# A two-layer hybrid decoder step on one core: y stored in four parts, products of ones ahead of the first tile, a norm's moment moved ahead of a weight split, full-size gated products first, and half of the natural cache pages loaded from another queue

## The chip, the cores and the metric

One NeuronCore of a Trainium2 chip runs the whole program. The metric is the device time of one execution in microseconds (us). For the kernel before it is 1236.15 us, the median of three runs (1232.76 to 1238.52).

Engines are named as the profile names them. PE is the matmul engine, with PEld its weight loads. DVE, ACT and POOL are the vector, scalar and GpSimd engines, and SP is the engine that only issues DMAs and waits. A name with a q at its end (SPq, PEq) is that engine's instruction queue.

## The reference

A prompt of 256 tokens and 8 single-token samples share the weights of 2 layers (model width 1024). In each layer

- `h = rmsnorm(x)`, and `h @ w_in` is cut into the inputs of three mixers;
- mixer 1 is latent attention: the prompt attends to itself, and each sample attends to 2048 cached tokens, kept as 16 pages of 128 tokens of a latent (256 wide) and a rotary key (32 wide), found through a page table;
- mixer 2 is gated linear attention (GLA) with a chunk of 64 tokens: `o = att @ v + q_dec @ S`, with a state S carried from chunk to chunk and a mask on `att`;
- mixer 3 is a pooling mixer;
- then `x += mix @ w_out`, cross-attention to a memory of 256 tokens, and a squared-ReLU MLP of width 4096.

The outputs are y of both groups (`x` after the last layer), the new caches and states.

## The kernel before

Tokens lie along the free axis (264 columns: 256 of the prompt, 8 of the samples) and features along the 128 partitions, as `xT[128, 8, 264]`. All weights come as units of 1 MB (128 x 2048 float32) through a ring of four slots. For each unit ACT rounds a high part into a second buffer (`split_units`), DVE subtracts it to get the low part (`split_unit`, L797), and PE makes three products per block of 128 features (`split_product`, L1504): high by high, high by low, low by high. One tile of output is 24 such products, a unit holds two tiles, and a tile goes to one of four PSUM banks that DVE empties. Five engine programs are written out by hand, each in its own order, and meet through semaphores. DVE's `step` waits for its own instruction, `tell` raises a semaphore, and `wait` waits for one.

**Start of layer 0** (DVE from L875). The first unit is split in halves, x is split into a high and a low part, the squares of x that ACT makes are summed (`x_sum`, L820), PE multiplies the sum by a matrix of ones (`mean_x`), and `norm_x` makes the moment from it (L834), tells ACT, which makes a logarithm and an exponential (`power`), and refines the root (`newton`, L789 to L791). Only then can DVE empty a bank (L905), which multiplies by the root. A `split_unit` stands ahead of `norm_x`. PE makes the two tiles of unit 0, the first of unit 1, then `mean_x`, then the second of unit 1; the next tile needs a bank back. PE's program begins with a wait for POOL's first memset, which fills `ones` (L383).

**Keys of the eight samples** (`keys(b)` on PE, ACT and DVE, b = 0 to 7). Each page is in the cache twice: transposed (`latT`, for the scores) and natural (`lat`, for the rotary keys and the values). PE goes through eight pairs of pages (`pair`, L1513, 8 matmul instructions for a pair); ACT squares each result and DVE sums it. After pair 3 ACT waits for all natural pages of b and copies their rotary part (`krN`, and its squares). After pair 5 PE turns `krN` (L1838) and makes the values of sample b - 1 (`values`, L1799), after which DVE tells `lat_used`. The rest of the layer's mixers (GLA, the prompt's attention) is cut into parts that `fill(b, n)` puts behind single pairs by the table `PLACES`. PE's parts 8 and 9 are `gla_out`, four chunks each: a full product `S` by `q_dec` of 128 x 128 weights and 64 columns (L1618, for chunks 1 to 3) and two products on a quarter of the array (L1621), chunk by chunk.

SP issues the transposed pages (L344): for sample b, pages 2n and 2n + 1 as soon as PE is through pair n of sample b - 1, so they come a whole sample ahead. In the last sample it also loads the memory (L347), behind page 7. POOL issues all 16 natural pages of b (L398) when `lat_used` gives back the buffer (two buffers, b odd or even), and then takes the maximum of sample b - 1 over the partitions (`partition_all_reduce`, L449). At the end of the keys SP waits for the natural pages of the last sample (L352) before it loads the next weights.

**The end.** In the last `ff2`, DVE adds tiles k = 0 to 7 into `xT` (`add_to_x`, L850), in twos, and tells `x_part` for each. After the last it tells `x_new`, and SP stores all of y with one DMA (L363) and waits for it.

Of the kernel before, what the change touches and what calls it, by code (L numbers as in the profile page):

```python
# [16 lines left out]
KD = D // P  # L17
TP, B = 256, 8
T = TP + B
# [100 lines left out]
POOL_STEPS = 20  # L120


def decoder(nc, units, xt, memt, pages, table, gains, mats, consts, gstate, pstate, pstate_nat,
            o_y, o_lat, o_kr, o_glap, o_glas, o_u, o_pool, o_mk, o_mv, gvs):
    ctx = ExitStack()
    with ctx:
# [157 lines left out]
        lat_in = [sem(f"lat_in{s}") for s in range(2)]  # L284
        half_in, x_in = sem("half_in"), [sem(f"x_in{a}") for a in range(2)]
# [14 lines left out]
        def _(sp):  # L300
            at = Counts(sems, SIGNALS)
            for l in range(DEPTH):
# [34 lines left out]
                sp.sem_inc(passed["sp"], 1)  # L337
                for b in range(B):
                    at_page = page_numbers(mybir.EngineType.SP, b * PAGES)
                    for pg in range(PAGES):  # L340
                        src = pages[bass.ds(at_page[pg] * DEPTH + l, 1), :, :].rearrange("a p n -> p (a n)")
                        if pg % 2 == 0:
                            sp.wait_ge(sems["pair_ready"], at["pair_ready"].free())
                        sp.dma_start(latT[:, pg, :], src[:, 0:256]).then_inc(lt_in[pg // 4], 16)  # L344
                        if b == B - 1 and pg == 7:
                            sp.wait_ge(sems["soft_t"], l + 1)
                            sp.dma_start(mg[:, :, 0:NM], memt).then_inc(mg_in, 16)  # L347
# [3 lines left out]
                sp.wait_ge(lat_in[(B - 1) % 2], 16 * PAGES * (l * (B // 2) + (B - 1) // 2 + 1))  # L351
# [10 lines left out]
            sp.wait_ge(sems["x_new"], 3 * DEPTH + 1)  # L362
            sp.dma_start(o_y, xT[:, :, :]).then_inc(y_out, 16)  # L363
            sp.wait_ge(y_out, 16)

        @block.gpsimd
        def _(pool):
# [24 lines left out]
            for l in range(DEPTH):  # L392
# [58 lines left out]
                for b in range(1, B):  # L451
                    at_page = page_numbers(mybir.EngineType.Pool, b * PAGES)
                    wait_ge(sems["lat_used"], at["lat_used"].free())
                    load(at_page, b % 2, range(PAGES))
                    maximum()
# [14 lines left out]
        def _(act):  # L470
# [57 lines left out]
            for l in range(DEPTH):  # L528
# [79 lines left out]
                def keys(b, mem=False):  # L608

                    for pair in range(PAGES // 2):  # L610
# [29 lines left out]
                        if pair == 3:  # L640

                            if b == 0:
                                act.wait_ge(gvs_out, 16 * (l + 1))
                            act.wait_ge(lat_in[b % 2], 16 * PAGES * (l * (B // 2) + b // 2 + 1))
                            f(krN[:, :, :], lat[:, b % 2, :, 256:288], ACT.Copy)
                            f(krQ[:, :, :], lat[:, b % 2, :, 256:288], ACT.Square).then_inc(sems["kr_sq"], 1)
# [99 lines left out]
        def _(dve):  # L746
# [84 lines left out]
            def norm_x():  # L831

                wait("mean_ready")
                step(v.tensor_scalar(m[:, 0:T], ps[:, 4, 0:T], 1 / D, EPS, ALU.mult, ALU.add))  # L834
                refine(P, T, rB[:, :])
# [38 lines left out]
            for l in range(DEPTH):  # L874
                if l == 0:  # L875
# [12 lines left out]
                    split_unit(hi_in)  # L888
                norm_x()
# [552 lines left out]
        def _(pe):  # L1442
# [105 lines left out]
            pe.wait_ge(pool_step, 1)  # L1548
            pe.sem_inc(sems["unit_used"], SLOTS)
            pe.sem_inc(sems["pair_ready"], PAGES // 2)  # L1550
            for l in range(DEPTH):
# [61 lines left out]
                def gla_out(gla_t, k):  # L1613

                    for c in range(4):
                        o = k * TP + 64 * c
                        if c:
                            mm(gla_t[:, o:o + 64], S[:, c - 1, P * k:P * k + P], gates[:, L_QD, 64 * c:64 * c + 64], start=True, stop=True)  # L1618
                        for j in range(2):
                            h = 2 * k + j  # L1620
                            ins = mm(gla_t[64 * j:64 * j + 64, o:o + 64], gvn[0:64, c, 64 * h:64 * h + 64], att[0:64, c, 64 * h:64 * h + 64],  # L1621
                                     start=c == 0, stop=True, skip_group_check=True)
# [168 lines left out]
                def values(b):  # L1791

                    wait("dec_exp")
                    pe.wait_ge(lat_in[b % 2], 16 * PAGES * (l * (B // 2) + b // 2 + 1))
# [365 lines left out]
```

## Time and profile before

| | |
|---|---|
| median of three runs | 1236.15 us (1232.76 to 1238.52) |
| the profiled execution | 1237.98 us |
| its span, first to last instruction | 1235.8 us |
| mean granted TensorE clock | 0.984 |
| PE busy | 1194.3 us (97%) |
| DVE busy | 795.0 us (64%) |
| ACT busy | 507.2 us (41%) |
| POOL busy | 199.1 us (16%) |
| DMA | 248.28 MB, mean 201 GB/s |

The durations below are those of the profiled execution, and 2.18 us of its time (1237.98 - 1235.8) lie outside the span. Matmuls are pipelined: their durations overlap, and what one costs is the distance from one start to the next. A float32 product counts as two instructions. A row of the timeline reads: start, duration, engine, line, operation, output<-inputs, size, count, and in brackets how long the engine was idle before it and what ended that.

### The profile page before, as it was taken

Reading aid. Unit: us, or ns where it says so; the run is one execution under the profiler, and the core shown is the slowest. Engines: PE = TensorE matmul, PEld = TensorE weight load, DVE = VectorE, ACT = ScalarE, POOL = GpSimd, SP = SyncE. Lnnn points to the kernel's source line nnn. Section 1 sums busy time; section 2 is a strip of 40 time slices with the busy share of each in tenths; the row PEclk is TensorE's granted clock in tenths of the full one; section 3 lists DMA queues with packets and bytes.
Section 4 is the critical chain, followed back from the end, with each engine's and each line's share of the span. In section 5 each row is a group of like instructions: output and inputs, shape, how many; then the busy total and the mean of one; then the engine's idle time right before and its main releaser. Section 6 shows DMA issues by size and latency. Waiting matters only on the chain.

```text
span 1235.8 us, 23860 instructions
## 1 busy us (share of the span) xinstructions
PE 1194.3 (97%) x9164; PEld 1080.2 (87%) x9164; DVE 795.0 (64%) x1343; ACT 507.2 (41%) x923; POOL 199.1 (16%) x342
## 2 busy tenths in 40 slices
PE   6999999989999999999999999999999989999998
PEld 6977877879997899999999777777998969999998
DVE  6577676686755776654455857766767567766441
ACT  5232433354442555544332324244344344655331
POOL 2262432510000000000014632343000000000000
PEclk9899999999999999999998999999999999999999
DMA  9534765754579545445474556567445983555452
GB/s 368 200 94 149 228 187 170 243 187 142 217 297 363 193 167 193 174 174 199 174 255 154 181 158 180 168 204 248 172 150 203 362 353 137 174 189 182 175 189 81
DMA packets 76623, 248.28 MB, mean 201 GB/s; under 512 B 11440, under 2 KB 46592, under 8 KB 56416
## 3 DMA queue, kind: packets, MB, share of 16 engines
q1 hardware_dynamic: 61120, 195.13, 44.5%
q0 software_dynamic: 13424, 45.47, 11.4%
q10 hardware_dynamic: 1968, 6.18, 1.3%
q8 instruction: 73, 1.20, 0.4%
q14 instruction: 38, 0.31, 0.1%
HBM read 239.50 MB, written 7.46 MB: 200 GB/s over the span
## 4 chain that ended last, share of the span: by engine, by line
PE 77%; DVE 9%; DMA 4%; ACT 3%; issue 3%; PEld 2%; POOLq 0%; DVEq 0%; POOL 0%; SPq 0%; PEldq 0%; ACTq 0%
PE ps L1504 49%; PE ps L1513 19%; DMA ring<-in_units 4%; DVE ring_r L797 2%; PE ps L1799 2%; PEld ps L1504 2%; PE ps L1962 1%; DVE ssn L1141 1%; DVE xg_r L813 1%; DVE rB L820 1%; ACT big_r L477 1%; DMA big<-in_pages 1%; ACT qkA L477 1%; ACT xg L477 1%; PE ps L1838 0%
## 5 line engine op out<-in xcount | busy, mean ns | idle before, releaser
L1513 PE MATMUL ps<-wuq_b,latT 128*128 128x260 f32 x1024 | 248.8, 394 | 2.9 <-ACT sc L477 2.9
L1504 PE MATMUL ps<-qkA_r,ring_r 128*128 128x264 f32 x864 | 248.6, 288 | 0.0
L1513 PEld LDWEIGHTS ps<-wuq_b,latT 128*128 128x128 f32 x1024 | 193.4, 194 | 47.4 <-issue 13.3
L398 POOL DMA_DIRECT2D big<-in_pages x256 | 138.7, 542 | 210.4 <-DVEq L761 180.2
L1504 PEld LDWEIGHTS ps<-qkA_r,ring_r 128*128 128x128 f32 x864 | 166.2, 192 | 0.0
L1504 PE MATMUL ps<-big_r,ring_r 128*128 128x264 f32 x512 | 145.5, 284 | 0.0
L797 DVE TENSOR_TENSOR ring_r<-ring,latT_r 128x2048 fp32r<-128x2048 f32 x41 | 94.0, 2292 | 58.6 <-ACT latT_r L477 57.8
L477 ACT ACTIVATE latT_r<-ring 128x2048 fp32r<-128x2048 f32 (+1 forms) x43 | 80.6, 1875 | 103.1 <-DMA ring<-in_units 103.1
L1504 PE MATMUL ps<-xg_r,latT_r 128*128 128x264 f32 (+1 forms) x384 | 110.3, 287 | 0.0
L477 ACT ACTIVATE qkA<-ps 128x512 f32<-128x512 f32 x86 | 51.0, 594 | 140.1 <-PE ps L1513 139.8
L1504 PE MATMUL ps<-qkA_r,latT_r 128*128 128x264 f32 x320 | 93.7, 293 | 9.7 <-DVE xg_r L813 9.4
L1504 PE MATMUL ps<-area_r,latT_r 128*128 128x264 f32 (+1 forms) x352 | 101.0, 287 | 0.0
L1504 PEld LDWEIGHTS ps<-big_r,ring_r 128*128 128x128 f32 x512 | 96.2, 188 | 0.0
L1141 DVE TENSOR_REDUCE ssn<-qkA 128x8 f32<-128x512 f32 x86 | 59.0, 686 | 50.9 <-ACT qkA L477 46.1
L797 DVE TENSOR_TENSOR ring_r<-ring,big_r 128x2048 fp32r<-128x2048 f32 x30 | 72.8, 2426 | 17.9 <-ACT big_r L477 16.4
L477 ACT ACTIVATE big_r<-ring 128x2048 fp32r<-128x2048 f32 x30 | 56.9, 1910 | 54.8 <-DMA ring<-in_units 54.8
L1504 PEld LDWEIGHTS ps<-xg_r,latT_r 128*128 128x128 f32 x384 | 73.6, 192 | 0.1
L1504 PE MATMUL ps<-qkB_r,ring_r 128*128 128x264 f32 x256 | 73.6, 288 | 0.0
L1504 PE MATMUL ps<-big_r,latT_r 128*128 128x264 f32 x256 | 72.3, 282 | 0.0
L1504 PEld LDWEIGHTS ps<-qkA_r,latT_r 128*128 128x128 f32 x320 | 61.4, 192 | 10.8 <-DVE ring_r L878 8.3
L1504 PEld LDWEIGHTS ps<-area_r,latT_r 128*128 128x128 f32 x352 | 67.0, 190 | 0.1
L1504 PE MATMUL ps<-qkA_r,qkB_r 128*128 128x264 f32 x224 | 64.3, 287 | 2.3 <-DVE area L905 2.0
(378 smaller groups left out, 2818.1 us busy)
## 6 DMA issues: line engine op xcount, KB each, us to landing
ring<-in_units SPq DMA_DIRECT2D x133, 1024.0 KB, 4.8
big<-in_pages POOLq DMA_DIRECT2D x256, 144.0 KB, 3.3
latT<-in_pages SPq DMA_DIRECT2D x256, 128.0 KB, 2.8
big<-in_units SPq DMA_DIRECT2D x12, 1024.0 KB, 10.1
mat<-in_mats POOLq DMA_DIRECT2D x2, 2048.0 KB, 12.1
mat<-in_units SPq DMA_DIRECT2D x4, 1024.0 KB, 7.9
xg<-in_memt SPq DMA_DIRECT2D x2, 1024.0 KB, 6.2
out_mk<-latT ACTq DMA_DIRECT2D x2, 1024.0 KB, 4.2
```

The source lines that it names most:

```text
L398: pool.dma_start(lat[:, s, pg, :], pages[bass.ds(at_page[pg] * DEPTH + l, 1), :, 256:544] .rearrange("a p n -> p (a n)")).then_inc(lat_in[ ...
L477: return nc.scalar.activation(out, in_, func, **kw)
L797: v.tensor_tensor(ring_r[:, s, :], ring[:, s, :], his[s].bitcast(FP32), ALU.subtract).then_inc(sems["unit_lo"], 1)
L813: v.scalar_tensor_tensor(xg_r[:, k, :], xT[:, k, :], gain[:, g + k:g + k + 1], hi_x[:, k, :].bitcast(FP32), ALU.mult, ALU.subtract).then_i ...
L820: step(v.tensor_tensor(rB[:, :], x_sqs[0] if k == 1 else rB[:, :], x_sqs[k % 4], ALU.add))
L1141: v.tensor_reduce(ssn[:, s, 2 * n:2 * n + 2, :], psq[(at["pair_sq"].n - 1) % 3].rearrange("p (g c) -> p g c", c=64), AXX, ALU.add).then_in ...
L1504: ins = mm(out, a(i, k), b(j, k), start=first and k + n == 0, stop=last and k == KD - 1 and n == 2)
L1513: ins = mm(out, a, b, start=i == 0, stop=i == len(pairs) - 1)
L1799: ins = mm(t[q:q + 32, 0:256], pr[:, pg, PR0 - H * b:PR0 - H * b + B * H], lat[:, b % 2, pg, 0:256], start=pg < 4, stop=pg >= PAGES - 4 + ...
L1962: ins = mm(t[32 * h:32 * h + 32, 0:NM], hot[:, c, b * H + h, :], u[:, h, c, :], start=b + c == 0, stop=b + c == B)
```

## The change

1. y: SP stores two of the eight blocks of `xT` at a time, each when DVE has told `x_part` for them. There are four DMAs of 264 KB in place of one of 1056 KB.
2. Ones: PE multiplies `ones` by `ones` 14 times, into a bank that is not in use yet, ahead of its first tile.
3. Norm: in layer 0, DVE makes the moment and tells ACT before the `split_unit` that stood ahead of `norm_x`, and refines the root after it.
4. GLA: in each half of `gla_out` the three full products come first, then the eight products on quarters of the array.
5. Natural pages: for samples 1 to 7, POOL issues pages 0 to 7, and SP pages 8 to 15: 8 to 11 behind its transposed page 13 and a wait for `lat_used`, 12 to 15 behind page 15. They count on a semaphore of their own, for which ACT (after pair 3), PE (in `values`) and SP (at the end of the keys) wait too, each with one more semaphore instruction.

```diff
@@ -118,6 +118,20 @@
 
 
 POOL_STEPS = 20
+
+
+def natural_by_pool(l, b):
+
+    first, half = 16 * PAGES, 8 * PAGES
+    layer = first + half * (B // 2 - 1) if b % 2 == 0 else half * (B // 2)
+    return l * layer + (first if b % 2 == 0 else half) + half * (b // 2)
+
+
+def natural_by_sp(l, b):
+
+    uses = B // 2 - 1 if b % 2 == 0 else B // 2
+    return 8 * PAGES * (l * uses + (b // 2 if b % 2 == 0 else b // 2 + 1))
+
 
 
 def decoder(nc, units, xt, memt, pages, table, gains, mats, consts, gstate, pstate, pstate_nat,
@@ -282,6 +296,7 @@
         mat_in = [sem(f"mat_in{s}") for s in range(2)]
         lt_in = [sem(f"lt_in{g}") for g in range(4)]
         lat_in = [sem(f"lat_in{s}") for s in range(2)]
+        lat2_in = [sem(f"lat2_in{s}") for s in range(2)]
         half_in, x_in = sem("half_in"), [sem(f"x_in{a}") for a in range(2)]
         STORES = 7
         once_in, con_in, layer_in, mg_in = (sem(n) for n in ("once_in", "con_in", "layer_in", "mg_in"))
@@ -335,6 +350,7 @@
                 sp.sem_inc(unit_in[IN_TILES % SLOTS], 16)
                 sp.wait_ge(tab_in, 16)
                 sp.sem_inc(passed["sp"], 1)
+                at["lat_used"].free()
                 for b in range(B):
                     at_page = page_numbers(mybir.EngineType.SP, b * PAGES)
                     for pg in range(PAGES):
@@ -342,13 +358,21 @@
                         if pg % 2 == 0:
                             sp.wait_ge(sems["pair_ready"], at["pair_ready"].free())
                         sp.dma_start(latT[:, pg, :], src[:, 0:256]).then_inc(lt_in[pg // 4], 16)
+                        if b and pg in (13, 15):
+                            if pg == 13:
+                                sp.wait_ge(sems["lat_used"], at["lat_used"].free())
+                            for pn in range(8, 12) if pg == 13 else range(12, PAGES):
+                                sp.dma_start(lat[:, b % 2, pn, :], pages[bass.ds(at_page[pn] * DEPTH + l, 1), :, 256:544]
+                                             .rearrange("a p n -> p (a n)")).then_inc(lat2_in[b % 2], 16)
                         if b == B - 1 and pg == 7:
                             sp.wait_ge(sems["soft_t"], l + 1)
                             sp.dma_start(mg[:, :, 0:NM], memt).then_inc(mg_in, 16)
                 sp.wait_ge(sems["mix_heads"], l + 1)
                 sp.wait_ge(stored, 16 * (STORES * l + 5))
                 sp.sem_inc(passed["sp"], 1)
-                sp.wait_ge(lat_in[(B - 1) % 2], 16 * PAGES * (l * (B // 2) + (B - 1) // 2 + 1))
+                sp.wait_ge(lat_in[(B - 1) % 2], natural_by_pool(l, B - 1))
+                sp.sem_inc(passed["sp"], 1)
+                sp.wait_ge(lat2_in[(B - 1) % 2], natural_by_sp(l, B - 1))
                 sp.sem_inc(passed["sp"], 1)
                 before_xk = U_IN + U_MK + U_MV + U_OUT + U_XQ
                 load_units(before_xk - U_IN, U_IN)
@@ -359,9 +383,10 @@
                 load_memory(1, before_xk + U_XK)
                 load_units(U_XO + U_FF1 + U_FF2, before_xk + U_XK + U_XV)
                 at["wide_used"].next(SLOTS + 2)
-            sp.wait_ge(sems["x_new"], 3 * DEPTH + 1)
-            sp.dma_start(o_y, xT[:, :, :]).then_inc(y_out, 16)
-            sp.wait_ge(y_out, 16)
+            for k in range(0, KD, 2):
+                sp.wait_ge(sems["x_part"], 3 * KD * DEPTH + k + 2)
+                sp.dma_start(o_y[:, k:k + 2, :], xT[:, k:k + 2, :]).then_inc(y_out, 16)
+            sp.wait_ge(y_out, 16 * (KD // 2))
 
         @block.gpsimd
         def _(pool):
@@ -451,7 +476,7 @@
                 for b in range(1, B):
                     at_page = page_numbers(mybir.EngineType.Pool, b * PAGES)
                     wait_ge(sems["lat_used"], at["lat_used"].free())
-                    load(at_page, b % 2, range(PAGES))
+                    load(at_page, b % 2, range(PAGES // 2))
                     maximum()
                 maximum()
 
@@ -641,7 +666,10 @@
 
                             if b == 0:
                                 act.wait_ge(gvs_out, 16 * (l + 1))
-                            act.wait_ge(lat_in[b % 2], 16 * PAGES * (l * (B // 2) + b // 2 + 1))
+                            act.wait_ge(lat_in[b % 2], natural_by_pool(l, b))
+                            if b:
+                                act.wait_ge(lat2_in[b % 2], natural_by_sp(l, b))
+                                act.sem_inc(passed["act"], 1)
                             f(krN[:, :, :], lat[:, b % 2, :, 256:288], ACT.Copy)
                             f(krQ[:, :, :], lat[:, b % 2, :, 256:288], ACT.Square).then_inc(sems["kr_sq"], 1)
                         fill(b, pair)
@@ -828,11 +856,14 @@
                     x_low(k, g)
                     x_sum(k)
 
-            def norm_x():
+            def norm_x(his=None):
 
                 wait("mean_ready")
                 step(v.tensor_scalar(m[:, 0:T], ps[:, 4, 0:T], 1 / D, EPS, ALU.mult, ALU.add))
-                refine(P, T, rB[:, :])
+                tell("moment")
+                if his:
+                    split_unit(his)
+                newton(P, T, rB[:, :])
 
             def head_scales(out, x, g, cols):
 
@@ -885,8 +916,9 @@
                     split_unit(hi_in)
                     for k in range(KD):
                         x_sum(k)
-                    split_unit(hi_in)
-                norm_x()
+                    norm_x(hi_in)
+                else:
+                    norm_x()
 
 
                 def key_queries(b):
@@ -1546,6 +1578,8 @@
                         between(i)
 
             pe.wait_ge(pool_step, 1)
+            for _ in range(14):
+                mm(ps[:, 7, 0:P], ones[:, :], ones[:, :], start=True, stop=True)
             pe.sem_inc(sems["unit_used"], SLOTS)
             pe.sem_inc(sems["pair_ready"], PAGES // 2)
             for l in range(DEPTH):
@@ -1612,14 +1646,16 @@
 
                 def gla_out(gla_t, k):
 
+                    for c in range(1, 4):
+                        o = k * TP + 64 * c
+                        mm(gla_t[:, o:o + 64], S[:, c - 1, P * k:P * k + P], gates[:, L_QD, 64 * c:64 * c + 64], start=c == 1, stop=False,
+                           skip_group_check=True)
                     for c in range(4):
                         o = k * TP + 64 * c
-                        if c:
-                            mm(gla_t[:, o:o + 64], S[:, c - 1, P * k:P * k + P], gates[:, L_QD, 64 * c:64 * c + 64], start=True, stop=True)
                         for j in range(2):
                             h = 2 * k + j
                             ins = mm(gla_t[64 * j:64 * j + 64, o:o + 64], gvn[0:64, c, 64 * h:64 * h + 64], att[0:64, c, 64 * h:64 * h + 64],
-                                     start=c == 0, stop=True, skip_group_check=True)
+                                     start=False, stop=True, skip_group_check=True)
                     return ins
 
                 def local(a):
@@ -1791,7 +1827,10 @@
                 def values(b):
 
                     wait("dec_exp")
-                    pe.wait_ge(lat_in[b % 2], 16 * PAGES * (l * (B // 2) + b // 2 + 1))
+                    pe.wait_ge(lat_in[b % 2], natural_by_pool(l, b))
+                    if b:
+                        pe.sem_inc(passed["pe"], 1)
+                        pe.wait_ge(lat2_in[b % 2], natural_by_sp(l, b))
                     t = bank()
                     pe.sem_inc(passed["pe"], 1)
                     for pg in range(PAGES):
```

## Rows read from the trace of the kernel before

**Rows 1.** Page, part 1: busy time, share of the span and instructions by engine.
```profile
PE 1194.3 (97%) x9164; PEld 1080.2 (87%) x9164; DVE 795.0 (64%) x1343; ACT 507.2 (41%) x923; POOL 199.1 (16%) x342
```

**Rows 2.** Page, part 4: the chain that ended last, share of the span by engine.
```profile
PE 77%; DVE 9%; DMA 4%; ACT 3%; issue 3%; PEld 2%; POOLq 0%; DVEq 0%; POOL 0%; SPq 0%; PEldq 0%; ACTq 0%
```

**Rows 3.** Timeline of the start of layer 0, PE, DVE and POOL.
```profile
0.86 0.20 POOL L383 MEMSET ones<- 128x128 f32 x1 [0.29 <-POOLq L2133]
8.66 0.42 PE L1504 MATMUL ps<-xg_r,latT_r 128*128 128x264 f32 x1
8.88 0.42 PE L1504 MATMUL ps<-qkA_r,ring_r 128*128 128x264 f32 x1
16.85 3.33 DVE L820 TENSOR_TENSOR rB<-rB,y 128x264 f32<-128x264 f32 x6
20.39 0.71 PE L1513 MATMUL ps<-rB,ones 128*128 128x264 f32 x2 [0.34 <-DVEq L761]
20.42 2.29 DVE L797 TENSOR_TENSOR ring_r<-ring,qkB_r 128x2048 fp32r<-128x2048 f32 x1 [0.24 <-ACT qkB_r L477]
24.06 0.43 DVE L789 SCALAR_TENSOR_TENSOR area<-y 128x264 f32<-128x264 f32 x1 [1.00 <-ACT y L477]
26.05 0.36 PE L1504 MATMUL ps<-qkA_r,qkB_r 128*128 128x264 f32 x1 [2.02 <-DVE area L905]
```

**Rows 4.** Timeline of PE: a piece of gla_out in sample 0, and small products in sample 6.
```profile
107.67 0.33 PE L1621 MATMUL ps<-ring 64*64 64x64 f32 x4
107.93 0.43 PE L1618 MATMUL ps<-sq,ring 128*128 128x64 f32 x2
108.29 0.33 PE L1621 MATMUL ps<-ring 64*64 64x64 f32 x4
218.22 1.85 PE L1513 MATMUL ps<-qbs,qkB 128*128 128x16 f32 x16
219.92 2.00 PE L1513 MATMUL ps<-wuq_b,latT 128*128 128x260 f32 x8
```

**Rows 5.** Timeline of the keys: POOL and ACT in layer 0, PE in both layers.
```profile
217.98 9.64 POOL L398 DMA_DIRECT2D big<-in_pages  x16 [12.13 <-DVEq L761]
230.45 0.63 ACT L477 ACTIVATE krN<-big 128x512 f32<-128x512 f32 x1 [1.78 <-DMA big<-in_pages]
231.75 0.63 PE L1838 MATMUL ps<-con,krN 128*128 128x128 f32 x4 [0.73 <-ACT qkA L477]
840.32 0.63 PE L1838 MATMUL ps<-con,krN 128*128 128x128 f32 x4 [1.61 <-ACT qkA L477]
```

**Rows 6.** Line L398, POOL's natural pages: time from issue to landing, min/median/max.
```profile
DMA to landing us min/median/max: 2.3/3.3/5.4
```

**Rows 7.** Timeline of SP: the 16 transposed pages of sample 0.
```profile
40.50 9.18 SPq L344 DMA_DIRECT2D latT<-in_pages  x16
```

**Rows 8.** Waits of SP from 60 to 260: us in total, times, longest.
```profile
SPq L344 <- PE ps L1513: 120.2, 51, 21.2
```

**Rows 9.** Waits, whole span, of PEld ahead of the products of `values`.
```profile
PEld ps L1799 <- issue: 2.4, 14, 0.2
```

**Rows 10.** Timeline of SP: the store of y.
```profile
1231.46 0.34 SPq L363 DMA_DIRECT2D out_y<-xT  x1
```

**Rows 11.** DMA issues: queue, count, KB each, median us from issue to landing.
```profile
out_y<-xT SPq DMA_DIRECT2D x1, 1056.0 KB, 3.9
out_lat<-area ACTq DMA_DIRECT2D x2, 264.0 KB, 3.1
gla_values<-krN POOLq DMA_DIRECT2D x2, 8.0 KB, 1.6
```

**Rows 12.** Windows: length, busy time of five engines, granted clock, DMA share, GB/s.
```profile
1232.00:1236.00 4.00, 0.00 (x0) 0.00 (x0) 0.00 (x0) 0.00 (x0) 0.00 (x0) 0.61 0.65 270
48.00:56.00 8.00, 8.00 (x47) 7.28 (x47) 0.94 (x4) 1.53 (x4) 2.14 (x4) 0.57 0.85 316
656.00:664.00 8.00, 8.00 (x65) 7.61 (x65) 2.29 (x7) 1.53 (x4) 4.22 (x8) 0.79 1.03 361
```
## The prediction

> **What bounds the kernel now.** I read the page first. PE is busy for 1194.3 of 1235.8 us [rows 1], and the chain that ended last lies on PE for 77% and on DVE for 9% [rows 2]. So only two kinds of edit can move the end: time taken off PE itself, and waits that leave PE idle. I then went with the timeline to the four places that the change touches, and asked at each what ended PE's idle time there.
>
> - Start of layer 0 [rows 3]: PE's spacing is 0.22 us for 264 columns (8.66 to 8.88), which is 264 at 1.2 GHz, the lower of its two levels. Even so it arrives early at the mean: it stands idle for 0.34 us and starts at 20.39, because DVE's sums of squares end at 16.85 + 3.33 = 20.18. Then the banks are full, and PE is idle for 2.02 us until 26.05.
> - GLA [rows 4]: PE has no idle time there, so what is saved in its stream is saved in full.
> - Keys [rows 5]: POOL's 16 natural pages take 9.64 us to issue. In sample 6 ACT stands idle for 1.78 us for the last of them, and PE then for 0.73 us; in layer 1 PE stands for 1.61 us at the same place.
> - The end: after DVE's last addition nothing runs but the store of y, 3.9 us [rows 10, 11].
>
> **The change, part by part.** The sum is made against the profiled execution, 1237.98 us (a span of 1235.8 and 2.18 around it).
>
> *Products of ones: 0.* PE may start them when POOL's memset ends, at 0.86 + 0.20 [rows 3]. I take the nearest row for a product with 128 columns of weights: 16 instructions from 218.22 to 219.92, 0.106 us each at full speed [rows 4]. At the lower level that is 0.212, and 28 instructions take 5.9 us, to about 7.1. Tile 0 was in its second product at 8.66, so the ones are hidden by the wait for x and the first half unit. They may let tile 0 run at the upper level, a saving of some 0.11 us for each product still at the lower one, but the mean waits for DVE's sums, which no product of PE feeds: PE only waits longer for 20.18. A gain is excluded by that wait; a loss is possible if the longer idle time costs clock later (below).
>
> *The moment ahead of the split: -0.1.* Before, the split ran from 20.42 for 2.29 us, then the moment (0.43, as its neighbours), then DVE was idle for 1.00 us while ACT made the root, and refined from 24.06 [rows 3]. Now DVE waits for the mean, which ends at 20.39 + 0.71 = 21.10, makes the moment to about 21.6 and the split to about 23.95, while ACT works beside it. So 1.0 us of waiting for ACT becomes 0.8 us of waiting for PE. Queued behind this on DVE are the refinement and the banks' evacuation, for which PE waits until 26.05; the low part of the next unit is ready at 23.95 in place of 22.71, still ahead of that. Bounds: 0 and -0.4.
>
> *GLA: -1.8.* One half of gla_out has four groups of quarter products at 107.93 - 107.67 = 0.26 and three full products at 108.29 - 107.93 = 0.36, in all 2.12 us [rows 4]. A full product is two instructions, and narrow ones in a row, with the same 128 x 128 weights, go at 0.106 each: 0.21. Three in a row are 0.64 in place of 1.08: 0.44 saved, in 4 places (two halves, two layers). Bounds: 0, if 0.36 belongs to these operands and not to the change of size; -2.5, if the 16 quarter instructions in a row speed up too, to half of 0.106 by their half of the columns. I take the first value, since the row is of the same weights.
>
> *Natural pages: -2.3, and +0.5.* 112 DMAs (8 pages, 7 samples, 2 layers) move from POOL's queue to SP's. In sample 6, POOL's eight take 4.8 us from 217.98 and land 3.3 us later [rows 5, 6], at 226.1. SP needs 9.18 / 16 = 0.57 us for a page [rows 7]. From the same release it issues four natural, two transposed and four natural pages, 5.7 us, to 223.7, landed by 227.0. ACT was ready for them at 230.45 - 1.78 = 228.67. So ACT's wait goes, and PE's 0.73 and 1.61 us with it [rows 5]; late next is PE's own pair 5, since ACT is then done with krN and its squares before PE gets there. POOL's maximum, which is queued behind its loads, comes some 4.8 us earlier.
> What now stands behind the new wait on SP are transposed pages 14 and 15 and those of the next sample. They run a whole sample ahead of PE, and SP was idle for 120.2 us of the first layer's keys waiting for PE [rows 8], against 56 x 0.57 = 32 us added. At the end of the keys the next weights start earlier, as the last pages land earlier; I give that nothing, because PE's next wait there ends on DVE.
> The price: PE gets one more semaphore wait and count in `values`, 14 times. The two or three it has now leave its weight loads idle for 2.4 us, 0.17 each time [rows 9]. I take 0.04 each, 0.5 in all; bounds 0 and 2.4. ACT's extra wait is hidden by its idle time.
>
> *y in four parts: -1.95.* The store takes 3.9 us [rows 11], and the DMA engines are busy for 0.65 of 4 us in that stretch [rows 12]: 2.6 us of moving and 1.3 us that do not depend on size. Only the last quarter comes after the last addition: 0.65 + 1.3 = 1.95. The first three leave during the last tiles, beside one last weight load that PE needs only microseconds later. Bounds by the nearest rows: a store of 264 KB in a busy stretch took 3.1, and 8 KB took 1.6 [rows 11], so -0.8 to -2.3. The Trainium skill, page DMA: Bandwidth & Descriptors, section Anatomy of one DMA, puts the fixed part at about 2 us, for DMAs that GpSimd issues; by it the last part would take 2.6 us and this term would be -1.3. No row here shows that fixed part for SP's queue, and I keep 1.95.
>
> Sum: 0.1 + 1.8 + 2.3 - 0.5 + 1.95 = 5.65. The profiled execution would come to 1232.3. It lies 1.83 above the median of 1236.15. The same work stood 6.9 us at the lower clock in layer 0 (0.43 x 2 x 8, granted 0.57) and 3.4 in layer 1 (0.79) [rows 12], which at half speed is 1.7 us: such stretches come and go between executions. Against the median I forecast 1236.15 - 5.65 = **1230.5**, 0.46% less.
>
> **The rivals.**
> *More comes* (to about 1227): GLA 2.5, y 2.3, the start 0.4, pages 2.3 at no price, 7.5 together, and one stretch at the lower clock, 1.7 us, fewer. For it speaks that most bounds are open on that side; against it that each end would have to come true.
> *Half of it is hidden* (1234.0): the pages arrive earlier, but DVE or ACT hold PE a little later in the same sample, so that only 0.9 of GLA and 1.3 of y remain, 2.2 in all. For it speaks that ACT and DVE stand between the pages and PE, each with its own queue of work; against it that ACT's idle time in sample 6 is larger than PE's.
> *SP's half comes too late* (slower, about 1250). Pages 12 to 15 are issued only behind PE's pair 7 of the sample before: six issues, 3.4 us, and the landing. ACT wants them after four more pairs of about 1.9 us (8 instructions in 2.00, [rows 4]), PE after six, some 11.5 us. It decides where a landing takes over 8 us; the longest here was 5.4 [rows 6]. At 9.4 PE would wait 1.3 us 14 times, 18 us, less some 4 that the rest brings.
> *The ones don't do what they say*: if the clock falls back while PE waits for DVE, the first tiles run as before, and the time is the forecast's, up to 1.7 us worse.
>
> **How the numbers follow.** The forecast, the ones included, gets 0.50; more 0.22; hidden 0.22; too late 0.06. About 0.5%, 6.2 us, is what a measurement of this kernel can tell from no change, so faster means below 1230.0. The forecast lies just inside: two fifths of it is below, 0.20, and with all of "more" that is 0.42. Same: 0.30 + 0.22 = 0.52. Slower: 0.06. The range goes from 1226.5 (all bounds good and a stretch of clock less) to 1236.5 (the bad bounds of GLA, y and the semaphores, and a stretch more); it leaves out "too late" and the tails, under 2 in 10.
>
> **What would show it.** Right: PE's first spacing about 0.11 and still a mean near 20.4; DVE's refinement within 0.2 us of 24.0; full products 0.21 apart; no wait of ACT for pages in sample 6, and L1838 without idle time; 2.0 us from the last store's issue to its landing. Wrong: a wait of PE for transposed pages or of ACT for SP's natural ones, full products still 0.36 apart, or a last store over 3 us.

## The result and the profile after

| | before | changed |
|---|---|---|
| median, runs of the first comparison | 1236.62 us (4 runs, 1232.76 to 1238.52) | 1223.31 us (4 runs, 1218.49 to 1227.22) |
| ratio, 95% interval | | 0.9889 [0.9858, 0.992] |
| all runs, those of the experiments included: mean | 1236.3 us (86 runs) | 1223.8 us (16 runs) |
| mean granted clock of these runs | 0.9868 | 0.9893 |
| the profiled execution, and its span | 1237.98, 1235.8 us | 1227.22, 1225.2 us |

The change makes the kernel 12.5 us faster (plus or minus 1.5, the 95% interval from the scatter of the two sets of runs), and the two profiled executions differ by 10.8. The forecast was 1230.5 with a range from 1226.5 to 1236.5. A gain of over 0.5% had a chance of 0.42 in it, and the time lies below the range.

The profile after, in the order of the prediction's steps. First the page's busy times:

```profile
PE 1190.7 (97%) x9192; PEld 1080.6 (88%) x9192; DVE 792.2 (65%) x1343; ACT 507.0 (41%) x923; POOL 140.9 (11%) x230
```

Beside [rows 1], PE has 28 instructions more (the ones) and is still busy for 3.6 us less. POOL has lost 112 DMAs and 58 us.

The start of layer 0, from the timelines of PE and DVE:

```profile
1.12 6.04 PE L1582 MATMUL ps<-ones 128*128 128x128 f32 x28 [1.12 <-POOL ones L408]
8.61 0.28 PE L1536 MATMUL ps<-qkA_r,ring_r 128*128 128x264 f32 x1
8.73 0.29 PE L1536 MATMUL ps<-qkA_r,latT_r 128*128 128x264 f32 x1
20.51 0.71 PE L1545 MATMUL ps<-rB,ones 128*128 128x264 f32 x2 [0.78 <-DVEq L789]
21.26 0.43 DVE L862 TENSOR_SCALAR area<-ps 128x264 f32<-128x264 f32 x1 [0.95 <-PE ps L1545]
24.05 0.43 DVE L817 SCALAR_TENSOR_TENSOR area<-y 128x264 f32<-128x264 f32 x1
26.02 0.36 PE L1536 MATMUL ps<-qkA_r,qkB_r 128*128 128x264 f32 x1 [1.87 <-DVE area L937]
```

Tile 0 now runs at a spacing of 0.12 us, the upper level, and it brings nothing here, as forecast: the mean starts at 20.51 (20.39 in [rows 3]), because it waits for DVE. The moment ahead of the split trades DVE's 1.00 us of waiting for ACT against 0.95 of waiting for PE; the refinement starts at 24.05 (24.06) and the first bank is back at 26.02 (26.05).

GLA, a half of `gla_out` in sample 0, from the timeline of PE:

```profile
110.81 0.78 PE L1651 MATMUL ps<-sq,ring 128*128 128x64 f32 x6
111.52 0.68 PE L1657 MATMUL ps<-ring 64*64 64x64 f32 x16
112.13 2.02 PE L1545 MATMUL ps<-wuq_b,latT 128*128 128x260 f32 x8
```

A half takes 112.13 - 110.81 = 1.32 us. Before it took 2.14 (from 107.67, [rows 4], to the product behind it at 109.81), so 0.82 goes in the half alone. Over each layer's two halves, with the weight load that stood idle in front of them, PE's starts move up by 1.83 us, in both layers: 3.66, where I had said 1.8.

The keys in sample 6 of layer 0, from the timelines of SP, POOL, ACT and PE, and last PE in layer 1:

```profile
217.14 1.89 SPq L365 DMA_DIRECT2D big<-in_pages  x4
220.28 1.93 SPq L365 DMA_DIRECT2D big<-in_pages  x4
217.72 4.79 POOL L423 DMA_DIRECT2D big<-in_pages  x8 [12.13 <-DVEq L789]
228.08 0.63 ACT L502 ACTIVATE krN<-big 128x512 f32<-128x512 f32 x1
230.60 0.60 PE L1877 MATMUL ps<-con,krN 128*128 128x128 f32 x4
833.88 0.60 PE L1877 MATMUL ps<-con,krN 128*128 128x128 f32 x4
```

The two queues share the issues, ACT copies `krN` without a wait, and the two waits of PE of [rows 5], 0.73 and 1.61 us, are gone. Across the sample PE's starts move up by 0.92 us in layer 0 and 1.80 in layer 1, 2.72 together. The semaphore added in `values` costs nothing that can be seen: PEld stands idle for it as before [rows 9].

```profile
PEld ps L1838 <- issue: 2.3, 14, 0.2
```

The end, from the timelines of DVE and SP, and the DMA issues of the last 5 us:

```profile
1222.29 0.43 DVE L881 TENSOR_TENSOR xT<-xT,ps 128x264 f32<-128x264 f32 x1 [2.50 <-PE ps L1536]
1222.81 0.33 SPq L388 DMA_DIRECT2D out_y<-xT  x1
out_y<-xT SPq DMA_DIRECT2D x1, 264.0 KB, 2.0
```

From the end of the last addition (1222.72) to the end of the span are 2.48 us. Before it was 1235.8 - 1231.28 = 4.52 (the addition started at 1230.85). So 2.04 us go here.

These are 3.66 + 2.72 + 2.04 = 8.4 us, and the measured gain is 12.5. One more difference stands in the trace, far from every edit: PE's wait of 0.94 us for a split of x in layer 1 has gone.

```profile
954.31 0.39 PE L1504 MATMUL ps<-qkA_r,big_r 128*128 128x264 f32 x1 [0.94 <-DVE xg_r L813]
```

That row is of the kernel before. And the mean granted clock of the runs is 0.0025 higher. The granted clock falls in short stretches. The windows of the kernel before show two that the profile after does not have at those places (the columns are those of [rows 12]):

```profile
806.00:810.00 4.00, 4.00 (x15) 2.88 (x12) 0.00 (x0) 0.00 (x0) 3.44 (x8) 0.57 0.87 286
956.00:960.00 4.00, 3.71 (x16) 3.50 (x17) 1.44 (x4) 1.32 (x3) 0.00 (x0) 0.57 0.58 209
```

A window of 4 us with one stretch in it has a granted clock of 0.57 on the mean, a loss of 0.43 x 4 = 1.7 us. The profiles have six to twelve stretches, partly at other places: the profile after has two, at 27 and 78 us, that the first one lacks. So what follows had to settle two things: whether the 8.4 us belong to the parts that the trace gives them to, and what the other 4 are.

### The profile page after: what moved, and what is told of

It reads as the page before. It is cut to its first block, busy times and chain, and to the rows that moved or that the text cites. A ratio compares the mean times of both kernels' runs of the same rounds, so it can differ in the third digit from the quotient of the medians.

```text
span 1225.2 us, 23935 instructions
## 1 busy us (share of the span) xinstructions
PE 1190.7 (97%) x9192; PEld 1080.6 (88%) x9192; DVE 792.2 (65%) x1343; ACT 507.0 (41%) x923; POOL 140.9 (11%) x230
## 4 chain that ended last, share of the span: by engine, by line
PE 82%; DVE 9%; DMA 3%; ACT 3%; issue 1%; PEld 1%; DVEq 0%; POOL 0%; PEldq 0%; ACTq 0%; POOLq 0%
PE ps L1536 52%; PE ps L1545 21%; DMA ring<-in_units 3%; PE ps L1838 2%; DVE ring_r L825 2%; PE ps L2001 1%; PEld ps L1536 1%; DVE ssn L1173 1%; ACT big_r L502 1%; ACT qkA L502 1%; DVE xg_r L841 1%; DVE rB L848 1%; ACT xg L502 1%; ACT area_r L502 0%; PE ps L1877 0%
## 5 line engine op out<-in xcount | busy, mean ns | idle before, releaser
L1545 PE MATMUL ps<-wuq_b,latT 128*128 128x260 f32 x1024 | 245.5, 391 | 2.9 <-ACT sc L502 2.9
L423 POOL DMA_DIRECT2D big<-in_pages x144 | 78.5, 545 | 194.4 <-DVEq L789 167.8
## 6 DMA issues: line engine op xcount, KB each, us to landing
mat<-in_mats POOLq DMA_DIRECT2D x2, 2048.0 KB, 12.4
```

The source lines that it names most:

```text
L423: pool.dma_start(lat[:, s, pg, :], pages[bass.ds(at_page[pg] * DEPTH + l, 1), :, 256:544] .rearrange("a p n -> p (a n)")).then_inc(lat_in[ ...
L1545: ins = mm(out, a, b, start=i == 0, stop=i == len(pairs) - 1)
```

## The experiments

The kernels before and after differ in five parts: GLA, pages, y, ones and moment. I ran each part alone (but for the moment, which ran with the ones) or left it out, and made two probes: e8 for the price of a change of size, and e9 for what the ones compute. A run of 12 executions has a mean good to about 2 us only, because the stretches of the clock come and go. So I read the traces for what a part does at its place, and put 216 times together in one fit.

| kernel | parts in it | runs | median us | ratio to before, 95% | mean clock |
|---|---|---|---|---|---|
| e1 | GLA | 12 | 1233.29 | 0.9982 [0.9959, 1.0006] | 0.9858 |
| e2 | pages | 12 | 1234.67 | 0.9985 [0.9961, 1.0009] | 0.9854 |
| e10 | y | 12 | 1236.35 | 0.9998 [0.9978, 1.0018] | 0.9863 |
| e3 | ones | 12 | 1231.35 | 0.9967 [0.9947, 0.9987] | 0.9887 |
| e9 | thin ones | 12 | 1233.68 | 0.9981 [0.9967, 0.9996] | 0.9877 |
| e6 | ones, moment | 12 | 1233.46 | 0.9962 [0.9937, 0.9988] | 0.9889 |
| e11 | GLA, pages | 8 | 1228.99 | 0.9941 [0.9917, 0.9965] | 0.9872 |
| e7 | GLA, pages, y | 6 | 1226.04 | 0.9903 [0.9873, 0.9933] | 0.9890 |
| e4 | all but ones | 6 | 1225.60 | 0.9903 [0.9877, 0.9928] | 0.9890 |
| e13 | all but GLA | 10 | 1228.91 | 0.9934 [0.9911, 0.9957] | 0.9880 |
| e14 | all but pages | 6 | 1225.20 | 0.9912 [0.9879, 0.9946] | 0.9895 |
| e15 | all but y | 6 | 1222.88 | 0.9904 [0.9873, 0.9935] | 0.9903 |
| e5 | all | 6 | 1224.42 | 0.9902 [0.9876, 0.9927] | 0.9890 |
| e16 | all | 6 | 1224.47 | 0.9895 [0.9862, 0.9927] | 0.9895 |

The fit is by least squares over the times of these kernels, of the four first runs of the changed one and of 86 runs of the kernel before: a constant, one term for each part, and the run's mean granted clock. The clock's term is 1.1 us for each 0.001; 0.1% of the span would be 1.2. The parts, at equal clock and then without the clock in the fit, each with its 95% interval:

| part | trace, us | fit at equal clock | fit of the times alone |
|---|---|---|---|
| GLA | -3.66 | -3.8 +- 0.6 | -4.6 +- 1.2 |
| pages | -2.72 | -3.1 +- 0.6 | -2.9 +- 1.2 |
| y | -2.04 | -1.5 +- 0.65 | -1.6 +- 1.2 |
| ones | 0 at the start | -2.0 +- 0.7 | -3.4 +- 1.3 |
| moment | 0 | 0.0 +- 0.9 | -1.1 +- 1.7 |

### GLA alone (e1), and the price of a change of size (e8)

```diff
+for c in range(1, 4):
+    mm(gla_t[:, o:o + 64], S[...], gates[...], start=c == 1, stop=False)
 for c in range(4):
-    if c: mm(gla_t[:, o:o + 64], S[...], gates[...], start=True, stop=True)
     for j in range(2): mm(gla_t[64 * j:..., o:o + 64], gvn[...], att[...], start=..., stop=True)
```

> The kernel before with the GLA order alone. Theory A (the parts add up as the two traces show them, and the stretches at the lower clock fall as they may): the half of gla_out takes 1.3 us in place of 2.1 in the trace, 3.7 us less in the four places, and the median is 3 to 4.5 us below the kernel before. My prediction's term: 1.8 us. Theory B (the changed kernel's further 3 to 5 us come from one part that regularly removes stretches at the lower clock, and this is not the part): 3.7 us, with a mean granted clock as before.

The median is 3.2 us below that of the kernel before, but its interval still holds no change and the mean is only 2.3 us lower; what carries the reading is the trace, where the half takes 1.32 us too (109.24 to 110.56). In e8 the changed kernel's half goes through the two sizes twice (here in words, not in code):

```diff
-full(1), full(2), full(3), quarters(0), quarters(1), quarters(2), quarters(3)
+full(1), quarters(0), quarters(1), full(2), full(3), quarters(2), quarters(3)
```

> The changed kernel with the order full 1, quarters of chunks 0 and 1, full 2 and 3, quarters of 2 and 3: three changes of size inside a half where the changed kernel has one and the kernel before six. If each change of size has a price (0.82 us saved for five changes: 0.16 each), a half takes 1.32 + 0.33 = 1.65 us in the trace, and the total is 1.3 us longer. If the gain came from having the eight quarter products in one row, it is lost mostly: 1.9 us or more. If it came from the full ones being in one row, as my prediction had it (0.36 to 0.21 each): the full 2 and 3 cost 0.36 + 0.21.

The half of e8 in the timeline of PE, and its weight loads in that of PEld:

```profile
110.68 0.33 PE L1651 MATMUL ps<-sq,ring 128*128 128x64 f32 x2
110.94 0.45 PE L1658 MATMUL ps<-ring 64*64 64x64 f32 x8
111.32 0.66 PE L1651 MATMUL ps<-sq,ring 128*128 128x64 f32 x4
111.91 0.45 PE L1658 MATMUL ps<-ring 64*64 64x64 f32 x8
112.29 2.02 PE L1545 MATMUL ps<-wuq_b,latT 128*128 128x260 f32 x8
...
110.46 0.41 PEld L1651 LDWEIGHTS ps<-sq,ring 128*128 128x128 f32 x2
110.94 0.31 PEld L1658 LDWEIGHTS ps<-ring 64*64 64x64 f32 x8
111.32 0.52 PEld L1651 LDWEIGHTS ps<-sq,ring 128*128 128x128 f32 x4
```

It takes 112.29 - 110.68 = 1.61 us, 0.29 more than 1.32, for two changes of size more: 0.145 each. The old order has eight changes with those at its ends, the new one two, and 1.83 / 2 / 6 = 0.15. So the price goes with the changes, in both directions. PEld shows what it is: behind products of the same size the weights of 110.68 are loaded from 110.46 on, ahead of it; at each change (110.94, 111.32) the load begins only with its product. The Trainium skill, page TensorEngine Tiling (Array Packing), section Key Properties, says that a change of the tiling mode drains the engine; the trace agrees as far as no weight load runs ahead across a change, and puts 0.15 us on each. One run of e8 took 1225.37 us, which can't show 1.2 us either way.

### Pages alone (e2), GLA and pages (e11)

The edit, without its waits and counts:

```diff
-load(at_page, b % 2, range(PAGES))
+load(at_page, b % 2, range(PAGES // 2))        # POOL
+for pn in range(8, 12) if pg == 13 else range(12, PAGES): sp.dma_start(lat[:, b % 2, pn, :], ...)
```

> The kernel before with the natural pages halved between POOL and SP alone. Theory A: 0.92 us in layer 0 and 1.80 in layer 1 at the end of the keys, 2.7 in all, mean granted clock as before. Theory B, if the pages are the part that removes low-clock stretches (those of sample 6 and 7 in both layers were gone in the changed kernel): 5 to 8 us, and a mean granted clock higher by 0.004 or more in most runs. My prediction's term: 1.8 us net.

> The kernel before with GLA and pages, neither y nor the start. Theory A: 3.7 + 2.7 = 6.4 us less at equal granted clock. If the two alone came out at 2.6 and 1.8 by the raw mean because their runs had more low-clock stretches by chance, this comes out near 6.4 by the raw mean as well; if low-clock stretches regularly take their place, near 4.4.

In both traces PE's two waits in sample 6 are gone, and its starts move up there by 0.92 and 1.80 us as in the changed kernel. The times alone are 1.5 and 7.7 us below the kernel before by the mean. At equal clock the fit gives the pages 3.1, which agrees with the 2.72 of the trace, and theory B for the pages falls: the clock of e2 is not higher than that of the kernel before but 0.0014 lower.

### y alone (e10)

The edit, without its waits:

```diff
-sp.dma_start(o_y, xT[:, :, :]).then_inc(y_out, 16)
+for k in range(0, KD, 2): sp.dma_start(o_y[:, k:k + 2, :], xT[:, k:k + 2, :]).then_inc(y_out, 16)
```

> The kernel before with y in four parts alone. My term: 1.95 us; the trace of the changed kernel: 2.05 at the end. Theory A: 2 us less by the mean, within the scatter of 1.5 of such a set of runs. If y is the part that brings more (B): 4 us or more. The wait of 0.92 us at 954 stays.

The last part again lands 2.0 us after its issue, and from the end of the last addition (1233.10) to that of the span (1235.6) are 2.5 us, as in the changed kernel. Yet the mean is only 0.5 us lower. In the profiled execution half of the gain is lost in layer 0, at a wait that no other of the 18 profiles has, and a stretch at the lower clock follows at 352 (more on this wait with e9):

```profile
349.53 0.40 PE L1505 MATMUL ps<-qkA_r,big_r 128*128 128x264 f32 x1 [0.93 <-DVE xg_r L814]
```

### The ones alone (e3), with the moment (e6), thin (e9)

```diff
+for _ in range(14):
+    mm(ps[:, 7, 0:P], ones[:, :], ones[:, :], start=True, stop=True)     # e3, e6
+    mm(ps[:, 7, 0:8], ones[:, :], ones[:, 0:8], start=True, stop=True)   # e9 in its place
```

> The kernel before with the 14 products of ones alone. Theory A: nothing, within 1 us, because DVE's refinement and the bank after it stay where they are (26.05 in the trace before). Theory B, if the ones are the part: 3 to 5 us less, with fewer low-clock stretches later. A third (C): a loss of 1.5 us or so, by a low-clock stretch in the idle time behind the mean, as the changed kernel had at 26.8.

> The kernel before with the ones and the moment ahead of the split: the whole edit of the start, alone. The ones alone were 4.3 us faster by the mean, with nothing gained at the start (the mean at 20.41 after 20.39) and a clock of 0.9887. Theory A: 0 to 1 us less than before, and the ones' 4.3 was chance. Theory B with the ones as the part: 4 us less and a clock near 0.989 again.

The ones alone brought 4.2 us by the mean, and again 4.2 with the moment, though the first tile that waits for a bank starts where it did (26.06 and 25.92, after 26.05). The comparison of the profiles gave the place: at 936 us ACT stores `out_mv`, and a ring load is due. In the kernel before:

```profile
936.85 0.45 ACTq L670 DMA_DIRECT2D out_mv<-latT  x1
947.48 1.92 ACT L477 ACTIVATE big_r<-ring 128x2048 fp32r<-128x2048 f32 x1 [5.33 <-DMA ring<-in_units]
949.42 2.29 DVE L797 TENSOR_TENSOR ring_r<-ring,big_r 128x2048 fp32r<-128x2048 f32 x1 [2.60 <-ACT big_r L477]
```

DVE is kept by this split, so its next low parts of x come late, and PE waits for 0.94 us at 954.31. In the profile after, 6.5 us earlier on the clock of its span:

```profile
930.32 1.86 ACTq L698 DMA_DIRECT2D out_mv<-latT  x1
939.82 1.92 ACT L502 ACTIVATE big_r<-ring 128x2048 fp32r<-128x2048 f32 x1 [2.80 <-DMA ring<-in_units]
```

The store's issue takes 1.86 us in place of 0.45, and yet ACT has the ring load 9.50 us behind the issue's start in place of 10.63. To tell what the ones compute from how many instructions they are, e9 gives them 8 columns.

> The kernel before with the 14 products of ones, but of 8 columns each in place of 128: the same 28 instructions in the same place, a tenth of the work. In all five profiles with the ones, and in none of the five without, three things differ at about 936 us, far from the start: ACT's issue of out_mv takes 1.4 to 2.2 us in place of 0.45, the next ring load lands 0.9 to 1.4 us earlier for ACT, and PE's wait of 0.92 us for xg_r (954.31 in the trace before) is gone or down to 0.4. The ones alone were 4.5 us faster by the mean of 24 runs. Theory D (28 more instructions in PE's program shift when its code is fetched, 74 packets of it in place of 73, and that shifts DMAs later; what the ones compute is of no matter): tile 0 runs at a spacing of 0.22 as without ones, yet out_mv's issue and the wait at 954 are as with the ones, and the time is as with the ones, 2 to 4.5 us below the kernel before. Theory E (their work matters, by the clock it sets or by tile 0's earlier end): tile 0 at 0.22, the wait of 0.92 is back, and the time is that of the kernel before, within 1.5 us.

The timeline of e9:

```profile
1.12 6.14 PE L1550 MATMUL ps<-ones 128*128 128x8 f32 x28 [1.12 <-POOL ones L383]
8.66 0.42 PE L1504 MATMUL ps<-xg_r,latT_r 128*128 128x264 f32 x1
8.88 0.42 PE L1504 MATMUL ps<-qkA_r,ring_r 128*128 128x264 f32 x1
...
936.58 1.31 ACTq L670 DMA_DIRECT2D out_mv<-latT  x1
...
946.02 1.92 ACT L477 ACTIVATE big_r<-ring 128x2048 fp32r<-128x2048 f32 x1 [3.29 <-DMA ring<-in_units]
```

Theory D holds: tile 0 runs at 0.22 us, the lower level, as without ones; yet `out_mv` takes 1.31 us, the ring load is there 9.44 us behind it, and PE's wait at 954 is gone. The mean is 3.0 us below the kernel before, and 2.0 at equal clock, as with the full ones. So what the ones compute is of no matter. That leaves the 28 instructions, or the 6.1 us for which they hold PE: e9 has both, and does not tell them apart. All 18 profiles agree on the issue:

| | 8 profiles without ones | 10 profiles with ones, thin ones included |
|---|---|---|
| packets of instructions on queue q8 | 73 | 74 |
| issue of `out_mv` in layer 1 | 0.45 us in all | 1.31 to 2.28 us |
| PE's wait of 0.92 to 0.94 us near 954 | in all | in one (e13) |
| PE's wait of 0.35 us for the first of two splits of x, at 437.88 in the first profile | in all | in none |
| a stretch at the lower clock from 946 to 964 | in 7 | in 2 |

In the profiles with ones where a wait near 954 is left, other than e13's, it is 0.36 to 0.40 us. The two waits are 0.94 + 0.35 = 1.29 us, of the 2.0 that the fit gives the ones at equal clock. The stretch, in 7 of 8 against 2 of 10, is another (0.88 - 0.20) x 1.7 = 1.2, and counts in the 3.4 without the clock. The smaller of the two waits, in the kernel before:

```profile
437.88 0.39 PE L1504 MATMUL ps<-qkA_r,latT_r 128*128 128x264 f32 x1 [0.35 <-DVE xg_r L813]
```

The DMA packets of the 18 profiles show what moves with the ones. Each packet of q8 brings 16 KB of instructions. In the kernel before, one of them falls into the ring load that ACT waits for; in e9 it falls on the issue of `out_mv` instead. The issue of that load by SP, then q8 from 940 to 947.5 in the kernel before, and q8 from 936 to 937 in e9:

```profile
940.17 0.33 SPq L309 DMA_DIRECT2D ring<-in_units  x1
q8 instruction: 1, 0.02, 0.8%
q8 instruction: 1, 0.02, 6.6%
```

In all 8 profiles without ones this packet starts 6.3 us behind the start of `out_mv`'s issue, inside the load, and the load takes 7.24 to 7.28 us from issue to landing. In all 10 with ones it starts within 0.45 us of the start of that issue; the issue is then the long one, and the load takes 5.80 to 6.42 us, but for e13 with 7.68, the one profile with ones that keeps the long wait. So the wait goes with the late ring load, and not with the length of the issue. Layer 0 agrees: there it is the kernels without ones whose packet starts within 0.65 us of `out_mv`'s issue, and whose issue is long (0.70 to 1.89 us, against 0.45 in all ten with ones). The wait that only e10 has there, at 349.53, follows a ring load of 7.09 us, against 5.74 to 6.09 in the other 17. Neither e10's late load nor e13's has a packet of q8 in it, so such a packet is not the only thing that makes a load late, and no run moved the packet alone.

### One part left out (e4, e7, e13, e14, e15), the kernels repeated (e5, e16, e12)

```diff
-for _ in range(14): mm(ps[:, 7, 0:P], ones[:, :], ones[:, :], ...)   # e4; e7 without the moment too; the rest in words
-full products of gla_out first                                      # e13
-half of the natural pages on SP                                     # e14
-y in four parts                                                     # e15
```

> The changed kernel without the products of ones. Theory A: the changed kernel's time, 13 us below the kernel before, within 1.5. Theory B with the ones as the part: 3 to 5 us slower than the changed kernel, some 9 us below the kernel before. Theory C: 1.5 us faster than the changed kernel.

> The changed kernel once more, unchanged, for more runs. Theory A (the parts add to 8.4 us as the traces show, the rest of the 13 was fewer low-clock stretches by chance): about 1226 to 1228, mean granted clock over all runs near the 0.9864 of the kernel before. Theory B (the changed kernel regularly has fewer low-clock stretches): about 1223, clock near 0.9895.

> The changed kernel with neither ones nor moment: GLA, pages and y alone. Theory A: 8.4 us below the kernel before (3.7 + 2.7 + 2.0). Theory B with the ones as the part: also 8.4, and 4 slower than the changed kernel; B with GLA, pages or y as the part: 12 to 13, as the changed kernel.

> The kernel before once more, unchanged, for a second profile of it. The waits of PE that end on an engine come again at the same places with the same lengths (2.02 for the banks, 0.73 and 1.61 for krN, 0.92 at 954), out_mv's issue takes 0.45 again; the stretches at the lower clock, 1.7 us each, fall partly at other places, and the time differs by them.

> The changed kernel with the old order of GLA. By the traces 3.7 us slower than the changed kernel at equal granted clock, some 5.7 less than the kernel before. If the higher clock hangs on GLA, its mean is back near 0.9868 and the time some 7 us above the changed kernel; if not, near 0.989 and 3.7 above it.

> The changed kernel with all natural pages on POOL's queue. By the traces 2.7 us slower than the changed kernel at equal granted clock, with the waits for krN of 0.7 to 1.1 and 1.2 to 1.6 us back in sample 6. If the higher clock hangs on the pages, its mean is back near 0.9868 and the time some 6 us above the changed kernel; if not, near 0.989 and 2.7 above it.

> The changed kernel with one store of y. By the traces 2.0 us slower than the changed kernel at equal granted clock. If the higher clock hangs on y (whose shorter end leaves less of the span to a PE with nothing to do), its mean is back near 0.9868; the time is then still only some 2 to 3 us above the changed kernel if that part of the clock lies behind the last product, and 5 if not.

> The changed kernel a third time. If its higher granted clock is regular, the mean of these runs is again near 0.989 and the time near 1224; if it was chance, near 0.987 and 1226 to 1227.

Without GLA the mean is 4.4 us above the changed kernel (1228.2 against 1223.8), without pages 1.2, without ones 1.1, without ones and moment 1.3, without y 0.1 below it. Each of these is good to about 2 us, so only GLA stands out. By its mean e7 lies 11.2 us below the kernel before, where 8.4 was expected for its three parts; its clock is 0.0022 higher, which makes 2.4. In e14 the waits for `krN` are back, 1.05 and 1.46 us. The repeated kernel before (e12) took 1234.68 us, with its waits on engines at the same places. The two for `krN` came out at 1.08 and 1.28 us in place of 0.73 and 1.61, not at the lengths expected, but their sum is the same to 0.02. It has eight stretches at the lower clock where the first profile had eleven ahead of its end, three of the eight elsewhere (26, 408, 705). The changed kernel's clock came out at 0.9890 and 0.9895 again, so it is regularly higher. But leaving out one part brings it back to 0.9868 in no case (0.9880 without GLA is the lowest). In a fit of the clock on the parts, the ones' 0.0013 +- 0.0010 is the only term clear of zero, and no part's interval reaches 0.0025. Theory B, that one part carries all of it, falls; which others add to it, and why, stays open.

## Why the prediction was wrong

The four places were right, and there the sum 8.4 of the traces stands against my 5.65. The steps, in its order:

- *Products of ones: 0.* **The step that failed outright** is "A gain is excluded by that wait". It holds for the start, where all came as said. But I costed the ones only where they stand. With them in PE's program a packet of instructions no longer falls into a ring load of layer 1, that load lands some 1.1 us earlier behind its issue (in nine of ten profiles), and two waits of PE far from the start, 0.94 and 0.35 us, are gone: the ones bring 2.0 +- 0.7 us at equal clock and 3.4 +- 1.3 with it. No row of the kernel before could price that; yet a bound of zero on the side of gain was not justified, since a change in the length of a program is a change too.
- *The moment: -0.1.* Right: the refinement at 24.05 was forecast within 0.2 of 24.0, and the fit gives 0.0 +- 0.9.
- *GLA: -1.8.* **Mis-sized by a factor of two**: 3.66. I saw 0.36 in place of 0.21 for a full product behind quarter products, and charged the three changes into a full product. The three changes back have a price too (a group of four quarter instructions took 0.26 us, and 16 in a row go at 0.61 / 16 = 0.038 each). I had that as the bound of -2.5 "if the 16 quarter instructions in a row speed up too", and set it too low, by half of the time of a product with 128 x 128 weights.
- *Natural pages: -2.3, and +0.5.* The gain came as said, 2.72 in the trace and 3.1 +- 0.6 in the fit. The price of the semaphore was 0, its lower bound. SP's issue took 0.48 us for a page, not 0.57, and the rival "SP's half comes too late" did not come: in the changed kernel's profile neither ACT nor PE waited for natural pages.
- *y: -1.95.* Right at the end: 2.04 us, and 2.0 from issue to landing. The fit's 1.5 +- 0.65 holds it.
- *The clock.* I let one stretch come or go. The changed kernel's runs have 0.0025 more, 1.1 x 2.5 = 2.7 us, a stretch and a half fewer on the mean.

8.4 from the traces, 1.3 from the two waits and 2.7 by the clock make 12.4, against 12.5 measured. That it comes so close is chance: the gain is known to 1.5 us only, and with the fit's own terms, 10.4 for the parts, the sum is 13.1. With GLA at 3.66 and no price for the semaphore, my sum would have come to 8.0 and the forecast to 1228.1. The rest, the ones and the clock, was in none of my cases: "more comes" had its 7.5 us from good ends of the bounds, and one stretch of clock.

## What to carry to other kernels

Count the changes between full and partial products of PE in both directions and at both ends of a group, at 0.15 us each here, and sort products of one size together. Read a wait at the place where an engine stands, as was done for the pages and the store: those terms came within half a microsecond. Where an edit changes the number of an engine's instructions, allow for a microsecond or three far away from it, compare the profiles all the way to the end, the places of the packets of instructions included, and add 28 idle instructions as a control before giving the gain to what the instructions do.

## What the runs showed that was not expected

- Fourteen products with 8 columns take as long as with 128: 6.14 and 6.04 us for 28 instructions, each with its weight load. Behind those with 8 columns the first tile still ran at the lower level (0.22 us), behind those with 128 at the upper (0.12).
- The issue of the same store on ACT's queue takes 0.45 us, or 0.70 to 2.28 where a packet of instructions starts within 0.65 us of it: in layer 0 without the ones and in layer 1 with them, in all 18 profiles. At the two places above, a ring load of 1 MB that takes 7.1 to 7.7 us in place of 5.7 to 6.4 comes with a wait of PE of 0.92 to 0.94 us.
- A stretch at the lower clock ahead of a wait costs nothing: in the ten profiles that have one between 64 and 76 us, PE's next wait for DVE (at 76.67 in the first) is 0.58 to 0.60 us, and in the eight others 2.27 or 2.28, longer by just the 1.7 us of a stretch.
